# Four instead of three Strassen blocks in each down projection, and one set of cross-quadrant copies for both token tiles

## The diff under test

A fourth pair (the second of chunk 1) is done by Strassen's scheme, so that each layer's list of blocks loses the ordinary block of rows 6 and 7 and gains a "raw" and a "sum" block; the last two Strassen pairs stand next to each other. The copies across quarters of both token tiles are made together: 16 copies of twice the size for each chunk in place of 32, with one semaphore for both tiles. The order of VectorE's and ScalarE's work in the down stage is rearranged to suit: the weight sums start earlier, and both tiles of a chunk are split one after the other. One weight split of the attention part moves up by two instructions.

```diff
-FAST = 3
+FAST = 4
 FAST_CHUNKS = 2
 RAW_AT = []
-BLOCKS += [("down", 6, 2, 0, D)]
 for n in range(FAST):
-    BLOCKS += [("down", 8 + 2 * n, 2, 0, D)]
+    if n < 3:
+        BLOCKS += [("down", 8 + 2 * n, 2, 0, D)]
     RAW_AT += [len(BLOCKS)]
     BLOCKS += [("raw", 2 * n, 2, 0, D), ("sum", 2 * n, 2, 0, D)]
...
-            def exchange(L, c, t):
-
-                pool.wait_ge(squares_ready[t], f_count(L, c))
+            def exchange(L, c):
+
+                for t in range(T):
+                    pool.wait_ge(squares_ready[t], f_count(L, c))
                 if L or c:
-                    pool.wait_ge(f_lo_ready, F_PARTS.before(L, (c, t)) - 1)
+                    pool.wait_ge(f_lo_ready, F_PARTS.before(L, (c, 0)))
                 if 0 < c <= FAST_CHUNKS:
                     pool.wait_ge(s_added, FAST_CHUNKS * L + c)
                 n = 32 * f_blocks(c)
                 for i in range(4):
                     for j in range(4):
-                        ins = nc.gpsimd.tensor_copy(crossed[t][32 * j:32 * j + 32, i * n:(i + 1) * n],
-                                                    squares[t][32 * i:32 * i + 32, j * n:(j + 1) * n])
-                ins.then_inc(crossed_in[t], 1)
+                        ins = nc.gpsimd.tensor_copy(work[32 * j:32 * j + 32, 4:6, i * n:(i + 1) * n],
+                                                    work[32 * i:32 * i + 32, 6:8, j * n:(j + 1) * n])
+                ins.then_inc(crossed_in, 1)
...
                 after(L, FIRST_DOWN)
                 hi_f(L, FFN_CHUNKS - 2, 0)
-                after(L, FIRST_DOWN + 1)
-                after(L, FIRST_DOWN + 2)
                 hi_f(L, FFN_CHUNKS - 2, 1)
-                for b in range(FIRST_DOWN + 3, RAW_AT[2]):
+                for b in range(FIRST_DOWN + 1, RAW_AT[2] - 1):
+                    after(L, b)
+                hi_f(L, FFN_CHUNKS - 1, 0)
+                hi_f(L, FFN_CHUNKS - 1, 1)
+                for b in range(RAW_AT[2] - 1, RAW_AT[3]):
                     after(L, b)
                 keep_m1(L)
-                after(L, RAW_AT[2])
-                hi_f(L, FFN_CHUNKS - 1, 0)
-                after(L, RAW_AT[2] + 1)
-                hi_f(L, FFN_CHUNKS - 1, 1)
+                after(L, RAW_AT[3])
+                after(L, RAW_AT[3] + 1)
                 sum_y(L, 1, 0)
...
                     if c == FFN_CHUNKS - 1:
+                        add_squares(L, 0)
                         swiglu(L, c, 0)
...
                     else:
                         swiglu(L, c, 1)
-                        add_squares(L, 0)
                         after(L, end)
-                first, second, third = RAW_AT
+                add_squares(L, 1)
                 after(L, FIRST_DOWN)
-                lo_f(L, FFN_CHUNKS - 2, 0)
-                squares_f(L, FFN_CHUNKS - 1, 0)
-                add_squares(L, 1)
-                after(L, FIRST_DOWN + 1)
-                after(L, first)
-                lo_f(L, FFN_CHUNKS - 2, 1)
-                squares_f(L, FFN_CHUNKS - 1, 1)
-                after(L, first + 1)
+                for t in range(T):
+                    lo_f(L, FFN_CHUNKS - 2, t)
+                for t in range(T):
+                    squares_f(L, FFN_CHUNKS - 1, t)
+                after(L, RAW_AT[0])
+                after(L, RAW_AT[0] + 1)
                 add_squares(L, 2)
-                after(L, first + 2)
-                after(L, second)
-                after(L, second + 1)
+                after(L, RAW_AT[1] - 1)
+                add_squares(L, 3)
+                after(L, RAW_AT[1])
+                after(L, RAW_AT[1] + 1)
+                lo_f(L, FFN_CHUNKS - 1, 0)
+                lo_f(L, FFN_CHUNKS - 1, 1)
+                after(L, RAW_AT[2] - 1)
+                after(L, RAW_AT[2])
                 join_first(L)
-                after(L, second + 2)
-                after(L, third)
-                lo_f(L, FFN_CHUNKS - 1, 0)
-                after(L, third + 1)
+                after(L, RAW_AT[2] + 1)
+                after(L, RAW_AT[3])
+                after(L, RAW_AT[3] + 1)
                 join_second(L)
-                lo_f(L, FFN_CHUNKS - 1, 1)
                 scale_y(L, 1, 0)
                 update_x(L, 1, 0)
```

More of the change, by code:

```diff
@@ L201, in trunk @@
         actT = {s: sb("actT_" + s, [P, D // P, SEQ], F32R) for s in "hl"}
-        fT = {s: sb("fT_" + s, [P, 33, P], F32R) for s in "hl"}
+        fT = {s: sb("fT_" + s, [P, 36, P], F32R) for s in "hl"}
         raw = sb("raw", [P, RAW, BLOCK])
@@ L242, in trunk @@
         fX = {s: sb("fX_" + s, [P, 18, P], F32R) for s in "hl"}
+        s_raw = work_row[:, 0:2 * BANK].rearrange("p (s k n) -> p s k n", s=4, k=2)
         sums = [gains[:].rearrange("p (a n) -> p a n", a=2), work_row[:, 0:4 * BANK].rearrange("p (a n) -> p a n", a=2)]
@@ L313, in trunk @@
         squares_ready = [sem(f"squares_ready{t}") for t in range(T)]
-        crossed_in = [sem(f"crossed_in{t}") for t in range(T)]
+        crossed_in = sem("crossed_in")
         f_hi_ready = sem("f_hi_ready")
@@ L373, in f_odd @@
             return crossed[t].rearrange("p (i k u b) -> p u k i b", i=4, u=2, b=32)[:, u]
-        def fast_pairs(c):
-            return min(2, FAST - 2 * c)
         def f_tiles(s, c, t):
[L381 to L384, removed]
+            if c < FAST_CHUNKS:
+                return fT[s][:, 14 * c + 4 * t:14 * c + 4 + 2 * t, :]
             if c == 2:
-                return fT[s][:, 25 + 4 * t:29 + 4 * t, :]
+                return fT[s][:, 28 + 4 * t:32 + 4 * t, :]
             if c < LAST:
@@ L391, in s_tiles @@
         def s_tiles(s, c):
-            return fT[s][:, 6:14, :] if c == 0 else fT[s][:, 21:25, :]
-        def s_raw(c):
-            return work_row[:, 0:4 * P * fast_pairs(c)].rearrange("p (s k n) -> p s k n", s=4, n=P)
+            return fT[s][:, 14 * c + 6:14 * c + 14, :]
         def f_part(s, c, t):
@@ L403, in f_from @@
         def f_from(c, t):
-            if t == 1 and c < FAST_CHUNKS:
-                return f_odd(c, t, 1) if c == 0 else f_view(c, t)[:, 1:4]
-            return f_view(c, t)
+            return f_odd(c, t, 1) if t == 1 and c < FAST_CHUNKS else f_view(c, t)
         def sums_of(n):
@@ L621, in _ @@
                 for c in range(FFN_CHUNKS):
-                    for t in range(T):
-                        exchange(L, c, t)
+                    exchange(L, c)
                 rms_y(L, 1, 0)
@@ L687, in hi_f @@
             def hi_f(L, c, t):
-                act.wait_ge(crossed_in[t], f_count(L, c))
+                act.wait_ge(crossed_in, f_count(L, c))
                 nc.scalar.activation(f_part("h", c, t), f_from(c, t), ACT.Copy).then_inc(f_hi_ready, 1)
@@ L695, in hi_s @@
                 act.wait_ge(s_added, FAST_CHUNKS * L + c + 1)
-                nc.scalar.activation(s_tiles("h", c), s_raw(c).rearrange("p s k n -> p (s k) n"), ACT.Copy
+                nc.scalar.activation(s_tiles("h", c), s_raw.rearrange("p s k n -> p (s k) n"), ACT.Copy
                                      ).then_inc(s_hi_ready, 1)
@@ L876, in _ @@
                         hi_f(L, c - 1, 0)
[L877 to L880, removed]
                         hi_f(L, c - 1, 1)
@@ L1135, in squares_f @@
                 if L or c:
-                    dve.wait_ge(crossed_in[t], f_count(L, c) - 1)
+                    dve.wait_ge(crossed_in, f_count(L, c) - 1)
                 nc.vector.transpose(squares[t][:, 0:n].rearrange("p (j k b) -> p j k b", j=4, b=32),
@@ L1147, in add_s @@
             def add_s(L, c):
-                for t in range(T):
-                    dve.wait_ge(crossed_in[t], f_count(L, c))
+                dve.wait_ge(crossed_in, f_count(L, c))
                 if L or c:
                     dve.wait_ge(s_lo_ready, FAST_CHUNKS * L + c)
-                s1, s3, s2, s4 = (s_raw(c)[:, q].rearrange("p k (i b) -> p k i b", b=32) for q in range(4))
-                a11, a12, a21, a22 = (f_odd(c, t, u)[:, 0:fast_pairs(c)] for t in range(T) for u in range(2))
+                s1, s3, s2, s4 = (s_raw[:, q].rearrange("p k (i b) -> p k i b", b=32) for q in range(4))
+                a11, a12, a21, a22 = (f_odd(c, t, u) for t in range(T) for u in range(2))
                 nc.vector.tensor_tensor(s3, a11, a21, ALU.subtract)
@@ L1162, in lo_s @@
                 dve.wait_ge(s_hi_ready, FAST_CHUNKS * L + c + 1)
-                nc.vector.tensor_tensor(s_tiles("l", c), s_raw(c).rearrange("p s k n -> p (s k) n"),
+                nc.vector.tensor_tensor(s_tiles("l", c), s_raw.rearrange("p s k n -> p (s k) n"),
                                         s_tiles("h", c).bitcast(F32), ALU.subtract).then_inc(s_lo_ready, 1)
@@ L1261, in _ @@
                 project(L, 4, 0)
+                after(L, 6)
                 scale_o(L, SWA, 1)
                 loT(L, ("mix", SWA, 0))
-                after(L, 6)
                 project(L, 4, 1)
@@ L1308, in _ @@
                         after(L, q)
[L1309 to L1317, removed]
+                    if c < FFN_CHUNKS - 1:
```

(7 more changed lines are left out.)

## The computation

```python
def rms_norm(x, g):
    xf = x.astype(jnp.float32)
    y = xf * lax.rsqrt(jnp.mean(xf * xf, axis=-1, keepdims=True) + EPS)
    return (y * g.astype(jnp.float32)).astype(x.dtype)

def hybrid_layer(x, cos, sin, w_in, b_in, w_out, g_attn_pre, g_attn_post, g_moba_out,
                 g_swa_out, sinks, g_ffn_pre, g_ffn_post, w_gate, w_up, w_down):
...
    mix = jnp.concatenate([mo, so], axis=-1)
    x = x + rms_norm(jnp.einsum('bse,ed->bsd', mix, w_out), g_attn_post)
    h = rms_norm(x, g_ffn_pre)
    f = jax.nn.silu(jnp.einsum('bsd,df->bsf', h, w_gate)) * jnp.einsum('bsd,df->bsf', h, w_up)
    x = x + rms_norm(jnp.einsum('bsf,fd->bsd', f, w_down), g_ffn_post)
    return x
```

## Where the time went without the edit

| | before |
|---|---|
| median of three runs | 565.14 us |
| profiled execution, its own time | 565.08 us |
| span in the profile | 563.3 us |
| PE busy | 555.9 us (99%) |
| DVE busy | 417.8 us (74%) |
| ACT busy | 305.0 us (54%) |
| POOL busy | 277.5 us (49%) |
| granted TensorE clock | 0.999 |
| chain that ended last | PE 95%, DVE 3%, ACT 1%, issue 1% |
| the copies across quarters (L605, POOL) | 384 copies, 238.5 us, mean 621 ns, median 288 ns, longest 2444 ns |

### Profiler output for the unedited kernel

The page is one execution under the profiler, slowest core; times in us unless marked ns, Lnnn a source line. Parts: engine busy times, 40 slices in busy tenths (PEclk is TensorE's granted clock), DMA queues, the critical chain, the costliest instruction groups (busy, mean ns, idle before and its releaser), DMA issues.

```text
span 563.3 us, 8935 instructions
## 1 busy us (share of the span) xinstructions
PE 555.9 (99%) x3370; PEld 458.1 (81%) x3370; DVE 417.8 (74%) x547; ACT 305.0 (54%) x432; POOL 277.5 (49%) x451
## 2 busy tenths in 40 slices
PE   8999999999999999999999999999999999999996
PEld 6878878888888888888888888888888888888884
DVE  6889895856757477879798987776847566658883
ACT  7576775564545353545547657574645453444630
POOL 1101002408696789999220001033296787999960
PEclk9999999999999999999999999999999999999999
DMA  8953533648464564448566343525665553734411
GB/s 354 365 225 147 194 131 133 229 156 317 158 225 157 216 223 150 150 149 293 185 246 223 130 169 130 209 78 222 228 258 179 195 202 106 290 127 173 157 68 74
DMA packets 18043, 107.35 MB, mean 191 GB/s; under 512 B 2256, under 2 KB 2640, under 8 KB 6480
## 3 DMA queue, kind: packets, MB, share of 16 engines
q1 hardware_dynamic: 18000, 106.78, 51.6%
HBM read 105.72 MB, written 1.05 MB: 190 GB/s over the span
## 4 chain that ended last, share of the span: by engine, by line
PE 95%; DVE 3%; ACT 1%; issue 1%; POOL 0%; DVEq 0%; POOLq 0%
PE bank L1427 79%; PE bank L1442 5%; PE bank L1504 4%; PE bank L1489 2%; PE bank L1530 2%; PE bank L1557 2%; DVE w_l L934 1%; PE bank L1498 1%; ACT work L738 0%; DVE work L1020 0%; DVE work L998 0%; DVE work L1021 0%; DVE work L1076 0%; DVE work L1026 0%; DVE x L1110 0%
## 5 line engine op out<-in xcount | busy, mean ns | idle before, releaser
L605 POOL COPY work<-work 32x128 f32<-32x128 f32 (+1 forms) x384 | 238.5, 621 | 73.4 <-DVE work L1137 57.5
L934 DVE TENSOR_TENSOR w_l<-raw,w_h 128x2048 fp32r<-128x2048 f32 x90 | 203.6, 2266 | 63.0 <-ACT w_h L656 62.7
L1427 PE MATMUL bank<-w_h,actT_h 128*128 128x512 f32 (+1 forms) x568 | 223.9, 394 | 0.0
L1427 PE MATMUL bank<-w_h,actT_l 128*128 128x512 f32 (+1 forms) x568 | 219.9, 387 | 0.0
L1427 PE MATMUL bank<-w_l,actT_h 128*128 128x512 f32 (+1 forms) x568 | 218.0, 386 | 0.0
L656 ACT ACTIVATE w_h<-raw 128x2048 fp32r<-128x2048 f32 x90 | 168.7, 1886 | 65.4 <-PE bank L1427 54.2
L1427 PEld LDWEIGHTS bank<-w_h,actT_h 128*128 128x128 f32 x568 | 106.8, 188 | 22.7 <-issue 2.0
L1427 PEld LDWEIGHTS bank<-w_h,actT_l 128*128 128x128 f32 x568 | 106.7, 188 | 22.0
L1427 PEld LDWEIGHTS bank<-w_l,actT_h 128*128 128x128 f32 x568 | 106.9, 188 | 20.2
L590 POOL TENSOR_TENSOR norms<-norms,constants 128x1 f32<-128x1 f32 x8 | 2.7, 344 | 130.2 <-ACT bank L765 130.2
L1504 PE MATMUL bank<-ident,work 128*128 128x128 f32 x228 | 31.4, 273 | 0.0
(11 more groups left out here) (115 smaller groups left out, 615.7 us busy)
## 6 DMA issues: line engine op xcount, KB each, us to landing
raw<-in_w_blocks SPq DMA_DIRECT2D x90, 1024.0 KB, 4.8
gains<-in_b_in SPq DMA_DIRECT2D x8, 256.0 KB, 5.6
work<-in_first_rest SPq DMA_DIRECT2D x3, 512.0 KB, 5.1
raw<-in_second_block SPq DMA_DIRECT2D x2, 512.0 KB, 7.0
x<-in_x SPq DMA_DIRECT2D x2, 512.0 KB, 13.9
gain_b<-in_g_attn_post SPq DMA_DIRECT2D x2, 512.0 KB, 9.1
gains<-in_g_ffn_pre SPq DMA_DIRECT2D x2, 512.0 KB, 7.3
gain_b<-in_g_ffn_post SPq DMA_DIRECT2D x2, 512.0 KB, 6.0
```

What stands on the lines that cost most here:

```text
L605: ins = nc.gpsimd.tensor_copy(crossed[t][32 * j:32 * j + 32, i * n:(i + 1) * n], squares[t][32 * i:32 * i + 32, j * n:(j + 1) * n])
L934: nc.vector.tensor_tensor(w["l"][:, slot(L, b), at:], raw[:, raw_slot(L, b), at:], w["h"][:, slot(L, b), at:].bitcast(F32), ALU.subtract). ...
L1427: ins = nc.tensor.matmul(bank[BANK_OF[name]][:, 0:n], left[s][:, k, :], right[r][:, k, c * BANK:c * BANK + n], start=first and k == 0 and ...
```

## Timing with the edit

The edit hardly moved the run time (+0.26%).

The changed kernel takes 566.64 us (median of 12 runs, 566.41 to 567.10) against 565.14 us before (12 runs, 565.04 to 565.41): a ratio of 1.0026 with a 95% interval of 1.0018 to 1.0033. It is slower by about 1.5 us, where 1.2 us less was forecast.

The account below looks back on a forecast made before the run. TensorE was taken to bound the kernel, busy 555.9 of 563.3 us. Six removed matmuls give 565.14 - 1.36 = 563.78 us without new waits; with possible small waits it predicted 563.9 us, range 563.2 to 565.6 us.

Parts of the forecast that it names:

- some tenths of new waiting: Down stage: the order's small slack makes a TensorE wait of some tenths of a us per layer possible.
- The removed matmuls: Down stage: one pair goes from 24 to 21 matmuls in each of two layers; 6 x 0.2267 = 1.36 us less.
- each block's low part ready 0.3 to 2 us before TensorE wants it: Down stage, new order: low parts of blocks come 0.3 to 2 us early, by the prediction's reckoning of the order.
- Copies mostly cost waiting, so halving their number brings the values earlier: GpSimd's copies (median 288 ns, longest 2444 ns): half as many should bring gated values earlier in sum, though tile 0 waits for tile 1.
- The way to the other side: Merged copies as long as the 32, chunk 4 late, last Strassen pair and late blocks each wait about 1.5 us per layer: 566.8 us; slower, 0.18.
- VectorE's room: Down stage: VectorE, busy 13.38 of 14 us mid-stage, gets 4.4 us more per layer; slack small, some idle at stage start.

## Review

### Why the prediction was wrong

It forecast 563.9 us, faster by the 1.36 us of six removed matmuls, with at most some tenths of new waiting. The kernel took 566.64 us against 565.14 us before.

- **The removed matmuls: right.** A fourth Strassen pair takes three matmuls out of each layer, 0.2267 us each, and TensorE sets the time. With the new waits taken away by order alone the kernel took 563.66 us against 565.41 us for the kernel before in the same comparison, 1.75 us faster. In its trace TensorE's way from its first blocks to its last matmul is 1.94 us shorter than before (534.90 against 536.84 us): 1.36 us for the matmuls and 0.57 us for the last item of this list.
- **The step that failed: "each block's low part ready 0.3 to 2 us before TensorE wants it".** The prediction counted VectorE's work but gave no time to the last chunk's copies across quarters, as if they were done when the queues came to them. The changed order puts the last chunk's rounding and splitting ahead of the rounding and splitting of the last Strassen pair's sum block. GpSimd's 16 copies of that chunk took 17.34 us in layer 0; ScalarE stood idle for 6.70 us behind them, and the sum block's split began at 254.63 us and was done at 256.92 us, 1.1 us after TensorE could have gone on. TensorE lost 1.5 us in each layer, 3.0 us in all. **This is the main cause of the slower time.** With all but one of the last chunk's copies left out the kernel took 563.55 us, with VectorE's work unchanged; with every copy made, but that chunk's rounding and splitting put behind all splits of weight blocks but the last, it took 563.66 us. Put back by only one place it took 566.35 us, as the wait moved on to the next two blocks.
- **"Copies mostly cost waiting, so halving their number brings the values earlier": right, and not enough.** With two sets of copies again, all else as changed, the kernel took 595.5 us (one run), and chunk 4's copies 21.31 us in place of 15.23. The last chunk's copies in layer 0 even ended at 252.04 us where the kernel before ended them at 268.24 us; but there nothing that TensorE needed soon stood behind them. And the wait of one copy is a whole VectorE instruction (2.20 us beside a 2.24 us split, against 0.29 us for a copy when VectorE is idle), and VectorE, with the fourth pair's weight sums and raw block among its work, was busy just when the last chunk was copied: eleven copies behind eleven instructions.
- **The way to the other side** (slower by over 0.2%, chance 0.18) was named as a queue that slips behind late copies, and with nearly the right time, 566.8 us. Its condition did not come about: merged copies did not take as long as twice as many (15.23 against 21.31 us for chunk 4), and chunk 4's copies held TensorE up nowhere; it was the last chunk, which is only half as wide. The kind of failure was foreseen; that its size fits is in part luck.
- **VectorE's room: the worry was unfounded.** The prediction put 4.4 us more on VectorE in each layer and feared for its slack; its busy time rose by 10.9 us in all (417.8 to 428.7), more than the 8.8 us reckoned. Part of the rest was left out of that sum: the fourth pair also needs more sums of the gated values, whose low parts took 5.7 us in place of 3.7. It fits all the same: with the last chunk's copies left out, and with all made but its rounding and splitting moved back, TensorE had no wait in the down stage.
- **A gain that was not in the sum:** the weight split moved up in the attention part shortened a stretch of TensorE in layer 0 from 2.49 to 1.92 us, 0.57 us. It is read from the traces of before and after; it was not tried alone.

### What to carry to other kernels

When a change puts more work on one engine, check what another engine does under it, and where its result stands in each in-order queue: an instruction that waits for a slow producer belongs behind everything that the bottleneck needs sooner. Here moving two roundings and two splits of small tiles turned 566.64 us into 563.66 us without taking any work away. A consumer moved forward in a queue has to be checked against the time at which its producer ends. Price GpSimd copies that run beside VectorE instructions with both operands in SBUF, as here, by the number and length of the instructions that they meet, not by their bytes alone.

### What the runs showed of the hardware

- The copies' pace followed VectorE's instructions one to one while VectorE was busy (eleven copies beside eleven instructions) and fell to 0.29 us a copy while it idled. So the 16 copies of the last chunk took 17.34 us, and 19.35 and 21.31 us in the two orders that filled VectorE's idle time, for the same bytes: filling VectorE's gaps made the copies later still.
- Stops of TensorE of over 5 us cost more than themselves: in the run with two sets of copies (595.5 us) the granted clock was 0.50, the lower level of 1.2 GHz, in the 5.5 us behind a stop of 5.3 us, and matmuls started 0.43 us apart in place of 0.2267; in the first 3 us behind the other three stops, of 5.7 to 6.6 us, it was 0.50 too. Behind the 0.95 us wait of the changed kernel the granted clock stayed at 1.00 (256.97 to 262.00 us).
